# The token copies kept in row order, their low half subtracted on VectorE, and the shared expert's down weights loaded last

## Chip, cores and metric

One core of one Trainium2 chip runs the program. The metric is the device time of one execution in microseconds; of the kernel before there are three.

## What is computed

Two transformer blocks run one after the other on one sequence of 256 tokens with 1024 features, all in fp32. The change lies in the middle of the first block: in its mixture of 64 experts, between the norm and the first expert. Cut to that, the reference is:

```python
h2 = modulate(rms_norm(x, norm2_g), shift2, scale2)
scores = sigmoid(h2 @ w_router)                       # 256 x 64
choice = scores + router_bias                         # 4 of 8 groups, then 8 of 64 experts
_, eidx = top_k(where(emask, choice, NEG), 8)
wts = take_along_axis(scores, eidx, 1); wts = wts / sum(wts) * 2.5
routed = sum over experts e of swiglu(h2[rows of e], w_gate_e[e], w_up_e[e], w_down_e[e]) * wts
y = routed + swiglu(h2, w_gate_sh, w_up_sh, w_down_sh)  # the shared expert
x = x + gate2 * y
```

## The kernel before

Tokens lie in two blocks of 128 partitions (`TB` = 2). The program is one hand-written instruction list per engine, tied by semaphores: every engine takes its own list strictly in the order of the code, and so does the queue of SyncE, which issues nearly all weight loads. Precision is kept by splitting an fp32 operand into a high part (fp32r, a copy on ScalarE) and a low part (the difference, a subtraction on VectorE) and adding the products.

The stretch of the change, engine by engine:

- VectorE finishes the attention output, normalises `h` for block 0 and then block 1 (L1318, L1707; each raises `h_ready`), and then waits for ScalarE's sigmoids of the router scores. `route(b)` (L1716 to L1744) is a chain of some twenty small operations for each block that ends in the chosen experts. After `route(1)` it raises `rt_sel`, waits for TensorE's counts (`rt_pos`), forms the row numbers (L1749 to L1756) and `pick_first` (L1395), the 0/1 matrices that gather the rows of the first four experts.
- ScalarE copies the transposed tokens out of PSUM (`tok_turned`, L1156), makes the high half of the tokens as they lie in token order (`tok_high`, L1151, which writes into `xt_hi` and raises `tok_hi`), and takes the sigmoids (`scores`, L1161).
- GpSimd makes the low half of the same copy (L781, into `xt_lo`, raising `xt_lo`). These copies are called `tok[0]` and `tok[1]`. They are laid out in 8 chunks of 128 features each: chunk c holds the features c, c + 8, c + 16 and so on, so that the read of `h` steps over 8 values (`h_chunks`) and a chunk is contiguous in the copy.
- TensorE transposes `h` (L1996), multiplies by the router weights (L2647), writes zeros into the four accumulators (`zero_sums`, L2161), does six of the eight chunks of the shared expert's first piece (L2190), and only then waits for the choice of experts (`rt_sel`) for the counts (L2655 to L2662), the last two chunks, some small products (L2667 to L2670), and `fill` (L2227). `fill` gathers rows: a chunk of `tok` is the stationary operand, `pick` the moving one, 8 products a call and 56 calls in the whole expert phase; the first four calls stand ahead of the first expert.
- Then 28 turns of one or two pairs of experts follow (`body`): gate and up (L2252), two fills, scatter of the turn before (L2289), transposes (L2262), down (L2277). Expert weights go through a ring of two places; a load of the ring waits until TensorE has used the place (`used_gu`, `y_ps`), and the third load also until VectorE has written the order of the experts (`ordered`).

The shared expert's six products ahead of the choice stand behind one wait for all of its weights, `pe.wait_ge(sh_in, 64)` at L2651: four loads, each adding 16. The four are two of 1 MB for gate and up (L629) and two of 0.5 MB for down (L632). The down weights themselves are used for the first time in turn 3 (`sh_down`, L2210). The four loads and the first two loads of the ring stand in SyncE's list like this:

```python
for k, n in enumerate(("w_gate_sh", "w_up_sh")):
    sp.dma_start(g_sh[:, k, :, :], ...).then_inc(sh_in, 16)
sp.wait_ge(in_["mods"], 512)
for k in range(2):
    sp.dma_start(d_sh[k], a["w_down_sh"][0][k * P:(k + 1) * P, :]).then_inc(sh_in, 16)
sp.wait_ge(M.lo_g, 2 * (G_WO + 1) + 2)
load_gate_up(0, (E - 1, E - 2))
```

Of the kernel before, what the change touches and what calls it, by code (L numbers as in the profile page):

```python
# [35 lines left out]
P = 128  # L36
# [91 lines left out]
def build(nc, a, out):  # L128
    ctx = ExitStack()
    with ctx:  # L130
# [299 lines left out]
        def cols(m):  # L430
# [5 lines left out]
        tok = [t[:, :, :].rearrange("p c t -> p (c t)").rearrange("p (b c n) -> p b c n", b=TB, c=DC)  # L436
               for t in (xt_hi, xt_lo)]
# [17 lines left out]

        h_chunks = h[:, :, :].rearrange("p b (n c) -> p b c n", c=DC)
# [31 lines left out]
        def _(sp):  # L488
# [141 lines left out]
            sp.wait_ge(in_["mods"], 512)  # L630
            for k in range(2):
                sp.dma_start(d_sh[k], a["w_down_sh"][0][k * P:(k + 1) * P, :]).then_inc(sh_in, 16)  # L632
# [5 lines left out]
            load_pair_down(1, (E - 3, E - 4))  # L638
            sp.dma_start(final_g, a["final_g"].rearrange("(o n) -> o n", o=1).to_broadcast([P, D])).then_inc(in_["gains"], 16)
# [67 lines left out]
        def _(pool):  # L707
# [71 lines left out]
            for b in range(TB):  # L779
                pool.wait_ge(tok_hi, b + 1)  # L780
                pool.tensor_tensor(tok[1][:, b, :, :], h_chunks[:, b, :, :], tok[0][:, b, :, :].bitcast(F32), ALU.subtract)\  # L781
                    .then_inc(M.xt_lo, 2)
# [20 lines left out]
        def _(act):  # L803
# [344 lines left out]
            def tok_high(b):  # L1148

                act.wait_ge(h_ready, 4 + b + 1)  # L1150
                act.activation(tok[0][:, b, :, :], h_chunks[:, b, :, :], ACT.Copy).then_inc(tok_hi, 1)  # L1151

            def tok_turned(q):

                act.wait_ge(M.xt_ps, 8 + q + 1)
                act.activation(quarter(tok_t, q), quarter_bank(0, q), ACT.Copy).then_inc(M.xt_hi, 1)  # L1156
# [6 lines left out]
            act.wait_ge(M.used_g, 2 * (G_WO + 1) + 2)  # L1163
            tok_turned(0)
            tok_turned(1)
            tok_high(0)
# [3 lines left out]
            tok_high(1)  # L1170
# [117 lines left out]
        def _(dve):  # L1288
# [415 lines left out]
            for b in range(TB):  # L1704
                roots(1, b)
                link(scaled(h[:, b, :], x[:, b, :], b, gain2))
                dve.tensor_tensor(h[:, b, :], h[:, b, :], shift2, ALU.add).then_inc(h_ready, 1)  # L1707
            dve.wait_ge(in_["rbias"], 16)
# [38 lines left out]
            route(1).then_inc(rt_sel, 1)  # L1747
            dve.wait_ge(rt_pos, 1)
# [34 lines left out]
            def over():  # L1783
                dve.wait_ge(summed, N_TURN)
                for b in range(TB):
                    ins = dve.tensor_tensor(h_chunks[:, b, :, :], tok[0][:, b, :, :].bitcast(F32),
                                            tok[1][:, b, :, :].bitcast(F32), ALU.add)
                ins.then_inc(h_again, 1)
                transposed(0, OV, 4)
                dve.wait_ge(w_back, 1)  # L1790
                dve.tensor_copy(w_over, bank(4)[:, 0:P].rearrange("p (b e) -> p b e", b=TB)).then_inc(w_there, 1)
                dve.wait_ge(w_there, 1)
                gated_phase("over", weight=w_over)
                dve.wait_ge(OV.used_d, E + 1)
# [191 lines left out]
        def _(pe):  # L1986
# [226 lines left out]
            def sparse_phase():  # L2213
                def fill(n):
# [8 lines left out]
                    for i in range(2):  # L2223
                        c = 2 * (n % 4) + i
                        for k in range(2):
                            for b in range(TB):
                                last = pe.matmul(fill_bank(n)[:, i * 4 * ROWS:(i + 1) * 4 * ROWS], tok[k][:, b, c, :],  # L2227
                                                 pick[:, q % 2, b, :], start=k == 0 and b == 0 and i == 0,
                                                 stop=k == 1 and b == TB - 1, skip_group_check=True)
# [555 lines left out]
```

## Time and profile before

| what | us |
|---|---|
| median of three executions | 1334.78 |
| lowest, highest | 1333.16, 1342.87 |
| the profiled execution | 1334.78 |
| its span, first to last instruction | 1333.0 |
| TensorE busy in the span | 1224.7 |
| VectorE, ScalarE, GpSimd busy | 542.6, 446.4, 49.3 |

The profiled execution is also the median one; 1.8 us of it lie outside the span. All stretches below are given in microseconds from the start of the span. The stretch that the change touches runs from about 258 to 293; the expert turns run from 292.5 to about 768, then the second block's parts follow.

### The profile page before, as it was taken

To read this page: it belongs to the slowest core of one execution; us is meant where nothing else is said; L and a number is where in the kernel's file an instruction comes from. 1 tells how busy PE (TensorE), PEld (TensorE's weight loads), DVE (VectorE), ACT (ScalarE), POOL (GpSimd) and SP (SyncE) were. 2 spreads that over 40 slices of the span, in tenths; PEclk is the share of its full clock that TensorE was granted. 3 is DMA by queue.
4 is the path that set the end of the run, shared out by engine and by line. 5 is a ranking of instruction groups with operands and counts; after the bars stand their busy time and mean duration, and the time that the engine had idled before them with its cause. 6 is when DMAs were issued, how large, how long until landed. Compare 5 with 4: busy or idle time off the path is not lost.

```text
span 1333.0 us, 16395 instructions
## 1 busy us (share of the span) xinstructions
PE 1224.7 (92%) x6554; PEld 851.8 (64%) x6554; DVE 542.6 (41%) x808; ACT 446.4 (33%) x657; POOL 49.3 (4%) x68
## 2 busy tenths in 40 slices
PE   5999998898999899789999759999989987999998
PEld 3877776664445354344454237888879866788886
DVE  0555546642121022111121165554467545544444
ACT  1344445231111122111222034444345544433332
POOL 0000000010000000000000020200010001000000
PEclk9899999879999999899999879999989978899999
DMA  9996655757999999999999997465615106465540
GB/s 372 340 367 234 222 201 177 283 215 311 407 421 421 389 421 421 419 383 421 420 421 421 400 262 252 158 215 186 230 41 190 63 1 221 133 201 184 189 144 32
DMA packets 115314, 359.53 MB, mean 270 GB/s; under 512 B 15092, under 2 KB 62629, under 8 KB 84334
## 3 DMA queue, kind: packets, MB, share of 16 engines
q1 hardware_dynamic: 113520, 352.71, 70.1%
q0 software_dynamic: 320, 3.46, 0.7%
q10 hardware_dynamic: 1406, 2.42, 0.5%
q8 instruction: 47, 0.77, 0.2%
q14 instruction: 21, 0.17, 0.0%
HBM read 355.37 MB, written 4.50 MB: 270 GB/s over the span
## 4 chain that ended last, share of the span: by engine, by line
PE 80%; DMA 10%; DVE 5%; ACT 3%; issue 1%; SPq 1%; POOL 1%; DVEq 0%; POOLq 0%; ACTq 0%
PE bank L2009 29%; PE bank L2252 15%; PE bank L2149 9%; DMA ring<-in_w_up_e 8%; PE bank L2277 5%; PE bank L2096 4%; PE bank L2227 3%; PE bank L2289 2%; PE bank L2025 1%; PE bank L2360 1%; PE bank L2382 1%; DMA arena<-in_w_ada 1%; PE bank L2065 1%; DMA raw_g<-in_ffn_w_gu 1%; PE bank L2138 1%
## 5 line engine op out<-in xcount | busy, mean ns | idle before, releaser
L1303 DVE TENSOR_TENSOR g_lo<-raw_g,g_hi 128x2048 fp32r<-128x2048 f32 (+2 forms) x84 | 192.7, 2295 | 117.1 <-ACT g_hi L824 58.8
L2009 PE MATMUL bank<-g_hi,xt_hi 128*128 128x512 f32 (+1 forms) x576 | 234.1, 406 | 5.8 <-DVE xt_lo L1925 2.2
L2252 PE MATMUL bank<-ring,xg 128*64 128x512 f32 (+1 forms) x1152 | 205.7, 621 | 27.3 <-DMA ring<-in_w_up_e 27.2
L2009 PE MATMUL bank<-g_hi,xt_lo 128*128 128x512 f32 (+1 forms) x576 | 227.1, 394 | 0.0
L2009 PE MATMUL bank<-g_lo,xt_hi 128*128 128x512 f32 (+1 forms) x576 | 226.4, 393 | 0.0
L2252 PEld LDWEIGHTS bank<-ring,xg 128*64 128x64 f32 (+1 forms) x1152 | 64.8, 129 | 163.9 <-issue 159.2
L2009 PEld LDWEIGHTS bank<-g_hi,xt_hi 128*128 128x128 f32 x576 | 110.5, 192 | 35.1 <-issue 10.2
L2009 PEld LDWEIGHTS bank<-g_hi,xt_lo 128*128 128x128 f32 x576 | 109.8, 191 | 23.4
L2009 PEld LDWEIGHTS bank<-g_lo,xt_hi 128*128 128x128 f32 x576 | 110.2, 191 | 20.8
L2277 PE MATMUL bank<-ring,a_t 128*64 128x512 f32 (+1 forms) x576 | 103.6, 602 | 1.4 <-DVE pickT L1414 0.9
L826 ACT ACTIVATE g_hi<-raw_g 128x2048 fp32r<-128x2048 f32 (+3 forms) x42 | 78.2, 1865 | 78.5 <-PE bank L2009 40.3
L1461 DVE SCALAR_TENSOR_TENSOR arena<-arena,w_row_of,bank 128x256 f32<-128x256 f32 x28 | 13.5, 481 | 204.5 <-ACT arena L956 204.4
L824 ACT ACTIVATE g_hi<-raw_g 128x2048 fp32r<-128x2048 f32 x44 | 84.1, 1914 | 23.7 <-PE bank L2009 18.1
L956 ACT ACTIVATE arena<-bank 128x256 f32<-128x256 f32 x28 | 10.8, 384 | 223.2 <-PE bank L2252 223.2
L1446 DVE TENSOR_TENSOR y_lo<-bank,y_hi 128x512 fp32r<-128x512 f32 x56 | 38.7, 691 | 104.6 <-ACT y_hi L942 104.6
L1323 DVE TENSOR_TENSOR d_lo<-raw_d,d_hi 128x2048 fp32r<-128x2048 f32 x20 | 48.5, 2423 | 45.7 <-ACT d_hi L870 45.7
L2277 PEld LDWEIGHTS bank<-ring,a_t 128*64 128x64 f32 (+1 forms) x576 | 30.7, 126 | 53.7 <-issue 49.6
L2149 PE MATMUL bank<-d_hi,at_hi 128*128 128x512 f32 x160 | 62.5, 390 | 0.0
L2149 PE MATMUL bank<-d_hi,at_lo 128*128 128x512 f32 x160 | 62.3, 389 | 0.0
L2149 PE MATMUL bank<-d_lo,at_hi 128*128 128x512 f32 x160 | 62.2, 389 | 0.0
L942 ACT ACTIVATE y_hi<-bank 128x512 fp32r<-128x512 f32 x56 | 33.4, 597 | 71.5 <-PE bank L2277 71.5
L870 ACT ACTIVATE d_hi<-raw_d 128x2048 fp32r<-128x2048 f32 x20 | 38.3, 1917 | 52.6 <-PE bank L2149 52.6
(364 smaller groups left out, 1655.6 us busy)
## 6 DMA issues: line engine op xcount, KB each, us to landing
ring<-in_w_gate_e SPq DMA_DIRECT2D x64, 1024.0 KB, 14.1
ring<-in_w_up_e SPq DMA_DIRECT2D x64, 1024.0 KB, 18.1
ring<-in_w_down_e SPq DMA_DIRECT2D x64, 1024.0 KB, 17.1
raw_g<-in_ffn_w_gu SPq DMA_DIRECT2D x44, 1024.0 KB, 9.5
raw_g<-in_w_in SPq DMA_DIRECT2D x26, 1024.0 KB, 7.4
raw_d<-in_ffn_w_down SPq DMA_DIRECT2D x22, 1024.0 KB, 4.9
ada_d<-in_w_ada SPq DMA_DIRECT2D x16, 1024.0 KB, 7.1
raw_g<-in_w_out SPq DMA_DIRECT2D x8, 1024.0 KB, 5.1
```

What stands on the lines that cost most here:

```text
L824: act.activation(dst, raw_gated(g, u), ACT.Copy).then_inc(S.hi_g, 1)
L826: act.activation(g_hi[:, u, 0:cols], raw_dense(g, u)[:, 0:cols], ACT.Copy).then_inc(S.hi_g, 1)
L870: act.activation(d_hi[:, :], raw_d[:, d % 2, :], ACT.Copy).then_inc(S.hi_d, 1)
L1303: dve.tensor_tensor(lo, raw, hi.bitcast(F32), ALU.subtract).then_inc(S.lo_g, 1)
L1323: dve.tensor_tensor(d_lo[:, :], raw_d[:, d % 2, :], d_hi[:, :].bitcast(F32), ALU.subtract)\
L1446: dve.tensor_tensor(lo, bank(5 + m), hi.bitcast(F32), ALU.subtract).then_inc(y_v, 1)
L2009: last = pe.matmul(out_, src[s][:, c, b * P:(b + 1) * P], w((g_hi, g_lo)[m], i), start=start and i == 0 and k == 0, stop=stop and i == len ...
L2096: last = pe.matmul(bank(banks[m // 2])[:, (m % 2) * T:(m % 2 + 1) * T], (g_hi, g_lo)[w][:, u, c * 512 + m * P:c * 512 + (m + 1) * P], (xt_ ...
L2149: last = pe.matmul(bank(2 * b + m), a_hl[i][:, c, b * P:(b + 1) * P], d_hl[w][:, c * D + m * 512:c * D + (m + 1) * 512], start=False, stop ...
L2227: last = pe.matmul(fill_bank(n)[:, i * 4 * ROWS:(i + 1) * 4 * ROWS], tok[k][:, b, c, :], pick[:, q % 2, b, :], start=k == 0 and b == 0 and ...
L2252: last = pe.matmul(bank(4)[r, :].rearrange("p (g n) -> p g n", g=2), xg[:, s // 2 % 2, c, at_:at_ + r.stop - r.start], gate_up_raw(pair, j ...
L2277: last = pe.matmul(bank(5 + m)[r, :], a_t[:, c, r], down_raw(pair, j, c, m), start=c == 0, stop=c == 1, skip_group_check=True)
```

## The change

Four edits go together. The copies `tok` keep the token's own feature order, so ScalarE and the subtraction read and write contiguous rows, and `fill` takes its stationary operand with a step of 8 values (`c:D:DC`). The subtraction goes from GpSimd to VectorE, as `tok_rest(b)`: block 0 after the second norm, block 1 after `route(1)` and its `rt_sel`. ScalarE's `tok_high` stands ahead of the copies from PSUM. SyncE issues the two down loads of the shared expert (with the wait for `mods` in front of them) behind the first two loads of the ring. TensorE's list and its waits are the same, but for the step.

```diff
--- before.py
+++ after.py
@@ -433,8 +433,7 @@
 
         HALF = {k: (0 if k == 2 else 2 if k == 4 else 4 if k == 9 else 6) for k in (2, 4, 9, 11)}
 
-        tok = [t[:, :, :].rearrange("p c t -> p (c t)").rearrange("p (b c n) -> p b c n", b=TB, c=DC)
-               for t in (xt_hi, xt_lo)]
+        tok = [t[:, :, :].rearrange("p c t -> p (c t)").rearrange("p (b n) -> p b n", b=TB) for t in (xt_hi, xt_lo)]
 
         def score(b):
             return rt[:, (12 + b) * E:(13 + b) * E]
@@ -452,8 +451,6 @@
         def xg_pair(n):
 
             return xg[:, n // 4 % 2, 2 * (n % 4):2 * (n % 4) + 2, :].rearrange("p c r -> p (c r)")
-
-        h_chunks = h[:, :, :].rearrange("p b (n c) -> p b c n", c=DC)
 
         def pair_bank(c):
             return bank(c // 2)[:, c % 2 * T:(c % 2 + 1) * T]
@@ -627,15 +624,15 @@
 
             for k, n in enumerate(("w_gate_sh", "w_up_sh")):
                 sp.dma_start(g_sh[:, k, :, :], a[n][0].rearrange("(p c) n -> p c n", c=DC)).then_inc(sh_in, 16)
-            sp.wait_ge(in_["mods"], 512)
-            for k in range(2):
-                sp.dma_start(d_sh[k], a["w_down_sh"][0][k * P:(k + 1) * P, :]).then_inc(sh_in, 16)
             sp.wait_ge(M.lo_g, 2 * (G_WO + 1) + 2)
             load_gate_up(0, (E - 1, E - 2))
             load_pair_down(0, (E - 1, E - 2))
             sp.wait_ge(M.used_g, 2 * (G_WO + 1) + 2)
             load_gate_up(1, (E - 3, E - 4))
             load_pair_down(1, (E - 3, E - 4))
+            sp.wait_ge(in_["mods"], 512)
+            for k in range(2):
+                sp.dma_start(d_sh[k], a["w_down_sh"][0][k * P:(k + 1) * P, :]).then_inc(sh_in, 16)
             sp.dma_start(final_g, a["final_g"].rearrange("(o n) -> o n", o=1).to_broadcast([P, D])).then_inc(in_["gains"], 16)
             sp.wait_ge(ordered, 1)
             for _, places, load, _, _ in TURNS[2:]:
@@ -776,10 +773,6 @@
             pool.wait_ge(in_["n1"], 16)
             pool.dma_start(n_dram, n_one.unsqueeze(0).to_broadcast([64, NH, NR])).then_inc(in_["nw"], 16)
             block_roots(1)
-            for b in range(TB):
-                pool.wait_ge(tok_hi, b + 1)
-                pool.tensor_tensor(tok[1][:, b, :, :], h_chunks[:, b, :, :], tok[0][:, b, :, :].bitcast(F32), ALU.subtract)\
-                    .then_inc(M.xt_lo, 2)
             double_roots()
 
             pool.wait_ge(in_["nb"], 256)
@@ -1148,7 +1141,7 @@
             def tok_high(b):
 
                 act.wait_ge(h_ready, 4 + b + 1)
-                act.activation(tok[0][:, b, :, :], h_chunks[:, b, :, :], ACT.Copy).then_inc(tok_hi, 1)
+                act.activation(tok[0][:, b, :], h[:, b, :], ACT.Copy).then_inc(tok_hi, 1)
 
             def tok_turned(q):
 
@@ -1161,13 +1154,13 @@
                 act.activation(score(b), score_bank(b), ACT.Sigmoid).then_inc(rt_sc, 1)
 
             act.wait_ge(M.used_g, 2 * (G_WO + 1) + 2)
+            tok_high(0)
             tok_turned(0)
             tok_turned(1)
-            tok_high(0)
+            tok_high(1)
             scores(0)
             tok_turned(2)
             tok_turned(3)
-            tok_high(1)
             scores(1)
             sh_silu(0, 0)
             sparse_phase()
@@ -1705,6 +1698,13 @@
                 roots(1, b)
                 link(scaled(h[:, b, :], x[:, b, :], b, gain2))
                 dve.tensor_tensor(h[:, b, :], h[:, b, :], shift2, ALU.add).then_inc(h_ready, 1)
+
+            def tok_rest(b):
+
+                dve.wait_ge(tok_hi, b + 1)
+                dve.tensor_tensor(tok[1][:, b, :], h[:, b, :], tok[0][:, b, :].bitcast(F32), ALU.subtract).then_inc(M.xt_lo, 2)
+
+            tok_rest(0)
             dve.wait_ge(in_["rbias"], 16)
 
             def sel01(b):
@@ -1745,6 +1745,7 @@
 
             link(route(0))
             route(1).then_inc(rt_sel, 1)
+            tok_rest(1)
             dve.wait_ge(rt_pos, 1)
             dve.scalar_tensor_tensor(out=od[:, 2:3], in0=bank(7)[:, 192:193], scalar=QROWS + 0.5, in1=od[:, 4:5],
                                      op0=ALU.is_lt, op1=ALU.max)
@@ -1783,8 +1784,7 @@
             def over():
                 dve.wait_ge(summed, N_TURN)
                 for b in range(TB):
-                    ins = dve.tensor_tensor(h_chunks[:, b, :, :], tok[0][:, b, :, :].bitcast(F32),
-                                            tok[1][:, b, :, :].bitcast(F32), ALU.add)
+                    ins = dve.tensor_tensor(h[:, b, :], tok[0][:, b, :].bitcast(F32), tok[1][:, b, :].bitcast(F32), ALU.add)
                 ins.then_inc(h_again, 1)
                 transposed(0, OV, 4)
                 dve.wait_ge(w_back, 1)
@@ -2224,7 +2224,7 @@
                         c = 2 * (n % 4) + i
                         for k in range(2):
                             for b in range(TB):
-                                last = pe.matmul(fill_bank(n)[:, i * 4 * ROWS:(i + 1) * 4 * ROWS], tok[k][:, b, c, :],
+                                last = pe.matmul(fill_bank(n)[:, i * 4 * ROWS:(i + 1) * 4 * ROWS], tok[k][:, b, c:D:DC],
                                                  pick[:, q % 2, b, :], start=k == 0 and b == 0 and i == 0,
                                                  stop=k == 1 and b == TB - 1, skip_group_check=True)
                     last.then_inc(ga_ps, 1)
```

SyncE's queue, between the loads of the shared expert (`w_gate_sh`, `w_up_sh`, `w_down_sh`) and the first read of the experts' order. Before:

```order
L629 DMA arena<-in_w_gate_sh 128x2048
L629 DMA arena<-in_w_up_sh 128x2048
L632 DMA arena<-in_w_down_sh 128x1024
L632 DMA d_sh_52<-in_w_down_sh 128x1024
L603 DMA ring<-in_w_gate_e 128x2048 x2
L603 DMA ring<-in_w_up_e 128x2048 x2
L612 DMA ring<-in_w_down_e 128x2048 x2
L603 DMA ring<-in_w_gate_e 128x2048 x2
L603 DMA ring<-in_w_up_e 128x2048 x2
L612 DMA ring<-in_w_down_e 128x2048 x2
L639 DMA final_row<-in_final_g 128x1024
```

And in the changed kernel:

```order
L626 DMA arena<-in_w_gate_sh 128x2048
L626 DMA arena<-in_w_up_sh 128x2048
L600 DMA ring<-in_w_gate_e 128x2048 x2
L600 DMA ring<-in_w_up_e 128x2048 x2
L609 DMA ring<-in_w_down_e 128x2048 x2
L600 DMA ring<-in_w_gate_e 128x2048 x2
L600 DMA ring<-in_w_up_e 128x2048 x2
L609 DMA ring<-in_w_down_e 128x2048 x2
L635 DMA arena<-in_w_down_sh 128x1024
L635 DMA d_sh_52<-in_w_down_sh 128x1024
L636 DMA final_row<-in_final_g 128x1024
```

The two loads of `w_down_sh` moved behind the twelve ring loads of 1 MB each.

VectorE's list in the changed kernel, at the end of the norm and at the end of `route(1)` (`rows_in` are the row numbers, `pick` the first 0/1 matrices):

```order
L1311 SCALAR_TENSOR_TENSOR h_tok<-x_res,stats,arena 128x1024
L1700 TENSOR_TENSOR h_tok<-h_tok,arena 128x1024
L1705 TENSOR_TENSOR xt_lo<-h_tok,xt_hi 128x1024
L1723 TENSOR_TENSOR arena<-arena 128x64
...
L1744 TENSOR_SCALAR arena<-arena 128x64
L1705 TENSOR_TENSOR xt_lo<-h_tok,xt_hi 128x1024
L1750 SCALAR_TENSOR_TENSOR od<-bank_7,od 128x1
L1752 SCALAR_TENSOR_TENSOR od<-bank_7,od 128x1
L1755 SCALAR_TENSOR_TENSOR rows_in<-bank_7,arena 128x64 x2
```

The two rows that write `xt_lo` are new there; before, they stood in GpSimd's list and nothing else of VectorE's list was different.

## Rows read from the trace of the kernel before

**Rows 1.** The page's chain that ended last, shares of the span by line.

```profile
PE bank L2009 29%; PE bank L2252 15%; PE bank L2149 9%; DMA ring<-in_w_up_e 8%; PE bank L2277 5%; PE bank L2096 4%; PE bank L2227 3%; PE bank L2289 2%; PE bank L2025 1%; PE bank L2360 1%; PE bank L2382 1%; DMA arena<-in_w_ada 1%; PE bank L2065 1%; DMA raw_g<-in_ffn_w_gu 1%; PE bank L2138 1%
```

**Rows 2.** The chain in order of time, 225 to 330: start us, us, what.

```profile
285.49 6.20 PE bank L2227 x32
...
292.52 7.02 PE bank L2252 x32
```

**Rows 3.** Timeline, TensorE, 274 to 284: start, us, instruction, count, [idle before <- releaser].

```profile
274.26 1.91 PE L2161 MATMUL bank<-zeros 128*128 128x512 bf16 x4
...
275.96 3.33 PE L2190 MATMUL bank<-arena,tok_t 128*128 128x256 f32 x12
...
281.77 0.43 PE L2655 MATMUL bank<-arena,con 128*128 128x64 f32 x2 [2.47 <-DVE arena L1744]
...
282.91 1.13 PE L2190 MATMUL bank<-arena,tok_t 128*128 128x256 f32 x4
```

**Rows 4.** Timeline, VectorE, ScalarE and GpSimd, 262 to 281.

```profile
262.36 1.23 DVE L1707 TENSOR_TENSOR h_tok<-h_tok,arena 128x1024 f32<-128x1024 f32 x1
...
266.20 2.08 ACT L1151 ACTIVATE xt_hi<-h_tok 128x1024 fp32r<-128x1024 f32 x1
268.43 2.86 POOL L781 TENSOR_TENSOR xt_lo<-h_tok,xt_hi 128x1024 fp32r<-128x1024 f32 x1 [4.42 <-ACT xt_hi L1151]
...
269.61 1.76 DVE L1723 TENSOR_TENSOR arena<-arena 128x64 f32<-128x64 f32 x1 [3.02 <-ACT arena L1161]
...
274.03 2.57 DVE L1740 TENSOR_SCALAR arena<-arena 128x64 f32<-128x64 f32 x1
...
274.50 0.22 ACT L1161 ACTIVATE arena<-bank 128x64 f32<-128x64 f32 x1 [0.94 <-PE bank L2647]
...
277.63 0.23 DVE L1723 TENSOR_TENSOR arena<-arena 128x64 f32<-128x64 f32 x1
...
280.51 0.20 DVE L1740 TENSOR_SCALAR arena<-arena 128x64 f32<-128x64 f32 x1
```

**Rows 5.** Timeline, SyncE's queue: DMA issues, 259 to 261.

```profile
259.21 0.96 SPq L612 DMA_DIRECT2D ring<-in_w_down_e  x2
260.22 2.13 SPq L639 DMA_DIRECT2D final_row<-in_final_g  x1
```

**Rows 6.** Line L632, the two loads issued at 234.8 and 235.3: issue to landing.

```profile
DMA to landing us min/median/max: 9.8/10.2/10.7
```

**Rows 7.** Line L612, the two down loads issued at 259.21 and 259.67: issue to landing.

```profile
DMA to landing us min/median/max: 22.7/23.6/24.6
```

**Rows 8.** DMA issues, 260.2 to 260.5: KB, us from issue to landing.

```profile
final_row<-in_final_g SPq DMA_DIRECT2D x1, 512.0 KB, 25.4
```

**Rows 9.** Windows of 1 us, TensorE: stretch, length, busy (x), granted clock, DMA share, GB/s.

```profile
276.00:277.00 1.00, 1.00 (x4) 0.50 0.96 401
277.00:278.00 1.00, 1.00 (x6) 0.94 1.03 426
...
284.00:285.00 1.00, 1.00 (x8) 0.50 0.10 41
...
290.00:291.00 1.00, 1.00 (x7) 0.61 0.00 0
```

**Rows 10.** Timeline, TensorE's weight loads, 230 to 236: `h_tok` read with a step of 8.

```profile
230.64 0.97 PEld L1996 LDWEIGHTS bank<-con,h_tok 128*128 128x128 f32 x8 [3.00 <-DVE h_tok L1673]
```

**Rows 11.** The same view and engine, 203 to 206: `att` read contiguously.

```profile
203.64 1.02 PEld L2620 LDWEIGHTS bank<-con,att 128*128 128x128 f32 x8
```

**Rows 12.** Timeline, TensorE, fills at two clocks.

```profile
287.42 0.63 PE L2227 MATMUL bank<-pick,xt_lo 128*128 128x256 f32 x2
...
287.84 0.63 PE L2227 MATMUL bank<-pick,xt_hi 128*128 128x256 f32 x2
...
291.05 0.40 PE L2227 MATMUL bank<-pick,xt_hi 128*128 128x256 f32 x2
...
291.29 0.40 PE L2227 MATMUL bank<-pick,xt_lo 128*128 128x256 f32 x2
```

## The prediction

> **What bounds the kernel now.** I read the page first, then the chain of waits in order of time, then the timeline of each engine from 257 to 293 us, and last the DMA landings and the granted clock of that stretch. The chain by line [rows 1] is nearly all TensorE: its dense products and the experts' products. The experts' loads are the one other large item. The stretch that the change touches is short, but the chain crosses it, and what happens in it moves all that follows: the first turn begins at 292.52 [rows 2], and the third load of the ring may start only after that turn has used its place. So each microsecond won or lost ahead of 292.5 is won or lost at the end, unless something else is waiting. I find nothing there that would take it up: loads 0 and 1 have landed by 284.3 (below), and all later loads are released by TensorE.
>
> Inside the stretch the chain goes through VectorE's routing to the counts at 281.77 [rows 3], then through the four fills from 285.49 on and the first turn [rows 2]. The timeline of TensorE shows that it had finished six chunks of the shared expert at 275.96 + 3.33 = 279.29 and stood idle for 2.47 us until the routing (DVE L1744) was done [rows 3]. So the routing is the limit now, by 2.5 us, and the shared expert's chunks are next.
>
> **What the moved subtraction gives.** In VectorE's rows [rows 4] one and the same operation takes two very different times: L1723 takes 1.76 us in block 0 and 0.23 in block 1; L1740 takes 2.57 in block 0 and 0.20 in block 1. Each long one lies within or at the end of a subtraction on GpSimd (268.43 to 271.29; the second began at 273.70 and took 2.84). That is 1.53 + 2.37 = 3.9 us of routing that goes when GpSimd's two subtractions go. Not all of it can be had: route(0) starts at 269.61 as before and would end at 277.6 - 3.9 = 273.7, but route(1) needs the second sigmoid, which ends at 274.72 [rows 4] behind TensorE. So route(1) starts at 274.77 in place of 277.63 and ends 2.86 us earlier, at 278.9. The counts are then held by the chunks until 279.29 in place of 281.77: 2.5 us gained, if nothing else changed.
>
> The new work is covered. A subtraction of 128 x 1024 on VectorE I price by L1707, 1.23 us. Block 0's runs at about 266.6 to 267.8, where VectorE idles 3.02 us before 269.61 [rows 4]. Block 1's stands between route(1) and the wait for the counts, where VectorE idled until TensorE's counts came back, about 1.3 us (281.7 to 283.0); what is queued behind it are the row numbers and pick_first. With that cover gone it would cost 1.2 us, no more. ScalarE's copy, 2.08 us with a stepped read, becomes at most that, and about half by its contiguous copies; block 0's now stands ahead of the first PSUM copy, where ScalarE waits for the transposes of the h that it copies: those must run first, about 1.2 us (8 of them take 0.97 [rows 10]). If it did not shrink, it would push the scores by 2.08 - 1.2 = 0.9 us, which the wait below would hide.
>
> **What the moved loads cost.** TensorE's list still waits at L2651 for all four loads of the shared expert before the six chunks. Before, the last was issued at 235.3 and had landed 10.7 us later, at 246.0 [rows 6], 30 us before TensorE asked for it. Now the two down loads stand behind twelve ring loads of 1 MB. The queue works first come, first served by these rows: of the last two ring loads one was issued at 259.21 and landed 22.7 us later, at 281.9; the next was issued at 259.67 and landed 24.6 later, at 284.3; the final gain of 0.5 MB was issued at 260.22 and landed 25.4 later, at 285.6 [rows 5, 7, 8]. So 1 MB takes 2.4 us and 0.5 MB some 1.25. The two down loads now take the place of that last one: issued at 260.2, landing at 285.6 and 286.8. TensorE, which is through with the zeros at about 276.2, waits until 286.8, and everything behind it in its list waits too: the six chunks, the counts, the row numbers, the fills, the first turn. The 2.5 us won on the routing vanish in this wait, and VectorE's new work is covered twice.
>
> The sum, from 286.8 on. The six chunks are 12 products. Of the 12 before [rows 3], the first 1.1 us ran at a granted clock of 0.5, the lower level (1.2 GHz), the other 2.2 us at 1.0 (2.4 GHz) [rows 9]; with a full-clock pace of f that is 1.1 / 2f + 2.2 / f = 12, so f is 0.23 us, and 0.46 at half (the 1.13 us for the last four, with their end, agree). TensorE has been idle for 10 us by 286.8, so I expect it to resume at half. The clock came back at about 277.05 [rows 9], 2.8 us after the zero products had begun at 274.26 [rows 3]; with the fills, which began at 285.1, it came back only near 290.8 [rows 9], 5.7 us later. All 12 at the full clock are 2.8 us, all at half 5.5. I take 2.8 us at half for six of them and 1.4 at full: 4.2 us, which is the nearest row's. The counts then start at 291.0 in place of 281.77: +9.2 us.
>
> From the counts to the first turn the kernel before took 10.7 us (281.77 to 292.5), with the clock at half from 284.0 to 290.8 [rows 9]. In that time 24 of the 32 products of the fills ran at 0.21 us each, the last 8 at 0.12 (the steps between their starts, 0.42 and 0.24 for two) [rows 12]. If the clock holds now, since TensorE is busy up to the counts and does not idle 2.47 us ahead of them, the fills take 3.8 us and not 6.2: 2.4 less. If it falls again as before, nothing is saved. I take 1.7 less, nearer to a clock that holds. The sum is 9.2 - 1.7 = +7.5 us. Its ends: +5.4 (chunks at 2.8 us, fills at full clock) and about +13 (chunks 5.5 us, the counts, last fills and what lies between at half too, worth another 2.6 us). On the profiled execution, which is the median one, 1334.8 + 7.5 = 1342.3 us.
>
> **The stepped weights.** Each of the 448 products of the fills now loads weights of 128 columns that lie 32 bytes apart. The trace has such loads: the transposes of h take the same step. At the full clock 8 of them took 0.97 us [rows 10]; 8 with contiguous weights took 1.02 [rows 11]. That is one every 0.11 us by (0.97 - 0.19)/7, and a fill's product takes 0.12. So I put the step at nothing. Its bounds: nothing below, since contiguous loads are already hidden behind the products; above, 0.21 in place of 0.12 each, if the loads went at the pace of the low clock.
>
> The Trainium skill (Advanced Engine Details and Errata, SBUF Cachelines) says that SBUF is read in lines of 16 bytes and that an access which goes to a new line each time pays a penalty. A step of 32 bytes does that for every value; by this rule the weight loads are slower, and the next paragraph but one gives what they would cost. The rows of the transposes do not agree with it for weight loads at a pace of 0.11 us.
>
> **Rivals.** First, on the other side: the down loads are there in time. If the 16 rings did not keep the order of issue, or the two small loads slipped in between the large ones before 276, TensorE would not wait, and the gain of 2.5 us on the routing would stand: 1332.3 us. For it: the loads' 0.5 MB need only 1.25 us each. Against it: landings follow the order of issue one by one 2.4 us apart, and the final gain, as small and issued right there, came last. It decides from the point where the last down load lands before 281.8; I give it 0.05.
>
> Second, the stepped weights cost time. 448 x 0.09 us is 40 us of TensorE. Line L2227 has 3% of the chain, 40 us [rows 1], of 448 x 0.12 = 54 that it takes in all, so three quarters lie on the path: +30 us on top of the 7.5, 1372 us. Against it stand the transposes; 0.06.
>
> Third, the low clock lasts from 286.8 until the first turn: +13 us, 1347.8. For it: up to 277.0 it was at half [rows 9] though TensorE had been busy with transposes and router products since h was ready. Against: it came back 2.8 us after the zero products, and here the chunks come first; 0.10.
>
> The forecast itself has 0.79. That the change does not do what it says has no room: the order of SyncE's and VectorE's lists shows both moves.
>
> **How the numbers follow.** A measurement of this kernel tells about 1% from no change, 13.3 us. The forecast and the first rival lie within 1%; the second is slower; the third lies on the edge, half and half. With 0.01 or so for noise that is slower 0.12, same 0.86, faster 0.02. The range goes from 1336 (the lower end of the sum, 1340.2, with some microseconds for the executions' own spread, which was 1333 to 1343 before) to 1349 (the third rival and a little more); it leaves out the first two rivals.
>
> **What would show it.** Right: in the changed profile TensorE's first product of L2190 starts at about 286.8 with some 10 us idle before it, released by the DMA of w_down_sh; that load lands some 26 us after issue; the routing ends at about 279; L1723 and L1740 of block 0 take about 0.2 us; the first turn begins at about 300; the fills' products stay at 0.12 us, and the length from the first turn to the end is as before. Wrong: L2190 starts at 276 (then the first rival), the fills' products are spaced wider at full clock (the second), or the turns themselves have become longer or shorter.

## Result, and the profile after

The changed kernel takes 1376.57 us (median of 4 runs, 1374.15 to 1377.81) where the kernel before takes 1333.97 (4 runs, 1329.23 to 1342.87): ratio 1.031, 95% interval 1.025 to 1.037. It is slower by 42.6 us. The forecast was 1342.3, with a range up to 1349: wrong. What came is the second rival, that the stepped weights cost time. Executions of one and the same kernel can lie some 9 us apart here, and two traces of one kernel of the experiments (e4 and e8) show where: one line of the second block, far from the change, took 45.8 us from its first product to its last in the one and 37.2 in the other, with a granted clock of 0.70 and of 0.84 from 1054 to 1110 us.

```profile
L2367 PE MATMUL bank<-arena x32: 376/556/792, 1054.4 to 1100.2; 64*128 64x256 f32 x32
L2367 PE MATMUL bank<-arena x32: 376/377/792, 1053.8 to 1091.0; 64*128 64x256 f32 x32
```

The chain by line of the changed kernel, from the page, answers to [rows 1]:

```profile
span 1373.8 us, 16392 instructions
...
PE bank L2009 28%; PE bank L2252 15%; PE bank L2149 9%; PE bank L2227 7%; PE bank L2277 6%; PE bank L2096 4%; PE bank L2289 3%; DMA ring<-in_w_up_e 2%; DMA d_sh<-in_w_down_sh 2%; PE bank L2025 1%; PE bank L2360 1%; PE bank L2190 1%; PE bank L2382 1%; DMA arena<-in_w_ada 1%; PE bank L2065 1%
```

Two lines are to be seen. The fills (L2227) have gone from 3% of the chain to 7%, and the waits for the ring's loads from 8% to 2%. A new item of 2% is the wait for the down loads.

The chain in time, up to the first turn, answers to [rows 2]:

```profile
262.52 23.93 DMA d_sh<-in_w_down_sh
...
286.50 4.84 PE bank L2190 x12
...
294.24 7.70 PE bank L2227 x32
...
302.77 7.02 PE bank L2252 x32
```

The first turn begins at 302.77, 10.25 us later than before. From there to the end it is 1373.8 - 302.8 = 1071.0 us, and before it was 1333.0 - 292.5 = 1040.5, which is 30.5 us more. This larger part of the loss lies inside the turns, where the change seemed to touch nothing but the step of an operand. The last scatter shows it (times in ns as shortest, median and longest, then first and last start in us), in the kernel before and then in the changed one:

```profile
L2289 PE MATMUL bank<-y_lo,pickT x112: 387/395/402, 318.6 to 775.0; 128*128 128x512 f32 x112
L2289 PE MATMUL bank<-y_lo,pickT x112: 387/393/400, 330.1 to 816.4; 128*128 128x512 f32 x112
```

The turns, from the first one's start to the last scatter, take 513.6 us where they took 482.5, which is 31.1 more; what lies behind them takes 557.4 for 558.0. The 32 products of the first four fills show the price: 7.70 us where [rows 2] has 6.20, and this time at the full clock.

TensorE's timeline around the wait and the first fills (start, us, products; in brackets the idle time and what ended it) answers to [rows 3, 12]:

```profile
274.44 1.49 PE L2161 MATMUL bank<-zeros 128*128 128x512 bf16 x3 [0.22 <-issue]
286.50 4.84 PE L2190 MATMUL bank<-arena,tok_t 128*128 128x256 f32 x12 [10.56 <-DMA d_sh<-in_w_down_sh]
291.17 0.33 PE L2655 MATMUL bank<-arena,con 128*128 128x64 f32 x2
...
295.04 0.64 PE L2227 MATMUL bank<-pick,xt_hi 128*128 128x256 f32 x2
295.52 0.65 PE L2227 MATMUL bank<-pick,xt_lo 128*128 128x256 f32 x2
```

The wait ahead of the six chunks is there as forecast, released by w_down_sh. The fills advance by 0.48 us for two products, 0.24 each; in [rows 12] it was 0.12 each at the full clock. The weight loads of that line with the high half (the low half reads alike), shortest, median and longest in ns, in the changed kernel and then in the one before:

```profile
L2227 PEld LDWEIGHTS bank<-pick,xt_hi x224: 312/337/344, 294.0 to 774.8; 128*128 128x128 f32 x112
```

```profile
L2227 PEld LDWEIGHTS bank<-pick,xt_hi x224: 186/189/337, 285.1 to 730.1; 128*128 128x128 f32 x112
```

The median has gone from 189 to 337 ns, in both halves. The minimum is what to look at: before it was 186, and now no load is under 312, so this is no matter of the clock. The chain inside the turns, a turn of the changed kernel and then one of the kernel before, shows what that makes:

```profile
496.95 6.87 PE bank L2252 x32
503.81 2.13 PE bank L2227 x8
508.46 1.93 PE bank L2227 x8
513.97 6.87 PE bank L2252 x32
```

```profile
489.41 6.87 PE bank L2252 x32
496.27 1.15 PE bank L2227 x8
499.93 0.95 PE bank L2227 x8
504.52 7.00 PE bank L2252 x64
```

The gate and up products (L2252) are the same 6.87 us. The two fills take 4.06 us where they took 2.10, and the turn 17.0 where it took 15.1. Here, where no transfer is waited for, the step is paid in full.

VectorE's rows answer to [rows 4]. They are the two operations that were long beside GpSimd, in block 0, and the two new subtractions:

```profile
266.33 1.22 DVE L1705 TENSOR_TENSOR xt_lo<-h_tok,xt_hi 128x1024 fp32r<-128x1024 f32 x1
...
269.37 0.23 DVE L1723 TENSOR_TENSOR arena<-arena 128x64 f32<-128x64 f32 x1 [1.82 <-ACT arena L1154]
...
272.25 0.20 DVE L1740 TENSOR_SCALAR arena<-arena 128x64 f32<-128x64 f32 x1
...
278.57 1.22 DVE L1705 TENSOR_TENSOR xt_lo<-h_tok,xt_hi 128x1024 fp32r<-128x1024 f32 x1
```

This part went as forecast: 0.23 and 0.20 us where 1.76 and 2.57 stood, and the routing ends at 278.65. Nothing came of it in this kernel, since TensorE was waiting until 286.5.

### The profile page after: what moved, and what is told of

The parts are those of the page before. It is cut to its first block, busy times and chain, and to the rows that moved or that the text cites. A ratio compares the mean times of both kernels' runs of the same rounds, so it can differ in the third digit from the quotient of the medians.

```text
span 1373.8 us, 16392 instructions
## 1 busy us (share of the span) xinstructions
PE 1271.6 (93%) x6551; PEld 900.1 (66%) x6554; DVE 540.8 (39%) x810; ACT 444.5 (32%) x657; POOL 43.6 (3%) x66
## 4 chain that ended last, share of the span: by engine, by line
PE 85%; DMA 6%; DVE 4%; ACT 3%; issue 1%; SPq 1%; POOL 1%; DVEq 0%; POOLq 0%; ACTq 0%
PE bank L2009 28%; PE bank L2252 15%; PE bank L2149 9%; PE bank L2227 7%; PE bank L2277 6%; PE bank L2096 4%; PE bank L2289 3%; DMA ring<-in_w_up_e 2%; DMA d_sh<-in_w_down_sh 2%; PE bank L2025 1%; PE bank L2360 1%; PE bank L2190 1%; PE bank L2382 1%; DMA arena<-in_w_ada 1%; PE bank L2065 1%
## 5 line engine op out<-in xcount | busy, mean ns | idle before, releaser
L2252 PE MATMUL bank<-ring,xg 128*64 128x512 f32 (+1 forms) x1152 | 202.2, 605 | 13.5 <-DMA ring<-in_w_up_e 11.8
L2252 PEld LDWEIGHTS bank<-ring,xg 128*64 128x64 f32 (+1 forms) x1152 | 62.9, 127 | 148.1 <-issue 145.5
L2227 PE MATMUL bank<-pick,xt_hi 128*128 128x256 f32 x224 | 77.1, 426 | 0.2 <-DVE over_i L1451 0.2
L2227 PEld LDWEIGHTS bank<-pick,xt_hi 128*128 128x128 f32 x224 | 63.5, 332 | 20.0 <-issue 19.7
L2227 PE MATMUL bank<-pick,xt_lo 128*128 128x256 f32 x224 | 72.4, 405 | 0.0
L2227 PEld LDWEIGHTS bank<-pick,xt_lo 128*128 128x128 f32 x224 | 64.9, 338 | 0.0
L929 ACT ACTIVATE xg<-bank 128x512 f32<-128x512 f32 x56 | 33.5, 597 | 91.4 <-PE bank L2227 91.4
## 6 DMA issues: line engine op xcount, KB each, us to landing
ring<-in_w_down_e SPq DMA_DIRECT2D x64, 1024.0 KB, 12.8
```

The costliest lines, as they stand in the source:

```text
L2252: last = pe.matmul(bank(4)[r, :].rearrange("p (g n) -> p g n", g=2), xg[:, s // 2 % 2, c, at_:at_ + r.stop - r.start], gate_up_raw(pair, j ...
```

## Experiments

My theory after the result: the fills' stepped weights cost 0.12 us per product, and TensorE's wait for the down loads costs about 9 us; the two are independent. Rivals: the turns have become longer because of the loads (other traffic, ring a few microseconds out of step), or the step is cheap by itself and the fills are slow for another reason. The line numbers of kernels with the chunk helper are 7 higher for VectorE, ScalarE and TensorE than in the changed kernel (L2197 for L2190, L2234 for L2227, L2259 for L2252). In e6, e7 and e10 an inserted line adds one more behind it, and in e9 they are 6 higher.

### The loads back in place, the step kept

```diff
             sp.dma_start(g_sh[:, k, :, :], ...).then_inc(sh_in, 16)
+            sp.wait_ge(in_["mods"], 512)
+            for k in range(2):
+                sp.dma_start(d_sh[k], ...).then_inc(sh_in, 16)
             sp.wait_ge(M.lo_g, 2 * (G_WO + 1) + 2)
...
-            sp.wait_ge(in_["mods"], 512)
-            for k in range(2):
-                sp.dma_start(d_sh[k], ...).then_inc(sh_in, 16)
```

> The changed kernel with the two down loads of the shared expert issued again ahead of the ring loads; the stepped weights, the subtraction on VectorE and ScalarE's order stay. Theory A (the step of 8 values slows each fill's product from 0.12 to 0.24 us and costs about 30 us in the turns, and the late loads cost about 10 us ahead of the first turn, and the two add up): the first product of L2190 starts at about 276 again, the first turn at about 292 in place of 302.8, the fills' products stay 0.24 us apart, and the time is 1376.6 - 10.5 = about 1366 us. Theory B (the late loads are behind most of the 41 us, since they shift the loads of the ring and the turns wait for them): about 1336 us, with the fills' products at 0.24 us hidden behind DMA waits.

Measured: 1363.26 us (4 runs), ratio 1.021 (1.016 to 1.025). TensorE's timeline:

```profile
274.32 3.26 PE L2190 MATMUL bank<-arena,tok_t 128*128 128x256 f32 x12
277.42 0.34 PE L2655 MATMUL bank<-arena,con 128*128 128x64 f32 x2
...
288.95 7.09 PE L2252 MATMUL bank<-ring,xg 128*64 128x512 f32 x32
```

The wait is gone and the counts start at 277.42, yet the kernel is still 28.6 us slower than the one before on the same chip (1334.65). So the late loads cost 1.031 - 1.021, some 14 us with an interval of about 9 either way; in the traces the first turn begins at 288.95 for 302.77, which is 13.8 us. I had expected it at about 292. It begins 3.6 us ahead of the kernel before, and the turns, 512.7 us to the last scatter, stay long: the rival that blames the loads for the turns is out.

### Contiguous chunks, the loads late

```diff
-                act.activation(tok[0][:, b, :], h[:, b, :], ACT.Copy)...
+                act.activation(tok_w[0][:, b], h_w[:, b], ACT.Copy)...
...
-                                last = pe.matmul(..., tok[k][:, b, c:D:DC],
+                                last = pe.matmul(..., tok_chunk(k, b, c),
```

Here `h_w` steps over 8 values of h and `tok_w` is contiguous, as in the kernel before; VectorE's subtraction reads h the same way, and its sum at the end of the turns writes it so.

> The changed kernel with the copies laid out in contiguous chunks again (ScalarE and VectorE read h with a step of 8, the fills' weights are contiguous); the late down loads, VectorE's subtraction and ScalarE's order stay. Theory A: fills' products 0.12 us apart at the full clock, L2190 still waits until about 286.5, the first turn starts at about 299, and the time is the prediction's 1341 to 1343 us. Theory B (the layout is not what costs): above 1365 us. A third possibility: the stepped read makes VectorE's subtraction as slow as it was on GpSimd (2.8 us), which the wait for the down loads would hide.

Measured: 1341.09 us (4 runs), ratio 1.004 (1.000 to 1.009). Its timeline:

```profile
287.58 4.89 PE L2197 MATMUL bank<-arena,tok_t 128*128 128x256 f32 x12 [9.76 <-DMA d_sh<-in_w_down_sh]
292.31 0.33 PE L2662 MATMUL bank<-arena,con 128*128 128x64 f32 x2
...
299.96 5.37 PE L2259 MATMUL bank<-ring,xg 128*64 128x512 f32 x24
```

This is the kernel that my forecast described, with the one term that I had put at nothing really at nothing (and with slower copies, 2.1 and 2.0 us, which the wait covers). The first turn begins at 299.96; I had written "about 300", and 1342.3 for the time. That it fits so closely is in part luck: the wait and the six chunks end 1.3 us later than forecast, and the stretch behind the counts gains 3.1 us where I had counted 1.7. The traced run is the longest of the four, 1347.98 us, and its excess lies behind the turns: the turns take 479.8 us, what follows 566.4 where the kernel before has 558.0. The wait was understood; the step was not.

### Both undone

The two edits above together.

> Both undone: contiguous chunks and the down loads ahead of the ring loads; what is left of the change is the subtraction on VectorE and ScalarE's copy ahead of the PSUM copies. If GpSimd's subtraction was what made L1723 and L1740 long (3.9 us, of which 2.5 to be had), the counts start at about 279.3 in place of 281.8 and the time is about 2.5 us under the kernel before, some 1331.5 us (0.2%, at the edge of what five rounds tell). If VectorE's own stepped subtraction lies on the path after route(1), the gain shrinks to 1 to 2 us. Rival: no gain, since TensorE's clock falls in another place; then within 1 us of the kernel before.

Measured: 1331.62 us (6 runs, 1327.18 to 1336.46), ratio 0.997 (0.993 to 1.001). What is left of the change, the subtraction on VectorE and ScalarE's order, can't be told from no change by these runs. In the trace the gain is there: the counts start at 279.67 for 281.77 and the first turn at 287.83 for 292.52. A small price takes a part of it: ScalarE's copy, stepped again, takes 2.15 us ahead of the first copy from PSUM, and TensorE's router products wait 0.68 us for it.

### How far apart: 2 values, 4 values

```diff
+        STEP = 2
+        tok_w = [t.rearrange("p b (g n j) -> p b g n j", g=DC // STEP, j=STEP) for t in tok]
+        def tok_chunk(k, b, c):
+            lo = c // STEP * P * STEP
+            return tok[k][:, b, lo + c % STEP:lo + P * STEP:STEP]
```

STEP is 2 in the one and 4 in the other; the loads are in their old place in both.

> The down loads in place, the copies laid out so that a fill's weights lie 2 values (8 bytes) apart. If the cost comes from touching a new line of 16 bytes with each value, as the Trainium skill has it (Advanced Engine Details and Errata, SBUF Cachelines), two values share a line and the fills' products are 0.12 us apart, weight loads 189 ns, time as the run with both undone (1331 to 1334 us). If any step other than 1 turns off a faster way of loading fp32r weights, it is 0.24 us and 337 ns as with 8, and about 1366 us.

> Down loads in their old place, weights of the fills 4 values (16 bytes) apart. Theory (every value of a column walk on its own 16-byte line is slow): as the step of 8, LDWEIGHTS of L2234 about 337 ns, a product every 0.24 us, one time of about 1363. Rival (the cost grows with the distance between values): a duration between those of 2 (198 ns) and 8 (337 ns), products 0.15 to 0.20 apart, 1345 to 1355.

Measured: 1336.41 us with 2 values (8 bytes) from one neighbour to the next, 1365.26 us with 4 (16 bytes), one run each. The first lies above the 1331 to 1334 expected; e8 times that kernel again. The weight loads, which decide here, of step 2 and of step 4:

```profile
L2234 PEld LDWEIGHTS bank<-pick,xt_hi x224: 193/195/332, 281.5 to 725.0; 128*128 128x128 f32 x112
```

```profile
L2234 PEld LDWEIGHTS bank<-pick,xt_hi x224: 308/330/338, 282.4 to 761.8; 128*128 128x128 f32 x112
```

Median 189 ns contiguous, 195 at a step of 2, 330 at 4, 337 at 8. Between 2 and 4 there is a cliff, and from 4 to 8, twice the distance, 7 ns more. A price that grows steadily with the distance is out. The Trainium skill (Advanced Engine Details and Errata, SBUF Cachelines) states lines of 16 bytes, and that at least two hits on a line are needed to hide the memory's latency. These runs agree with it: at a step of 2 a line holds two of the values, at 4 and at 8 one. They don't show the length of the line: a limit at 8 bytes of distance would give the same four numbers, and a step of 3 values, which could tell, was not run.

### Why the transposes had shown nothing

```diff
-                        ins = pe.transpose(bank(base + q)[:, i * P:(i + 1) * P], h[:, b, 4 * (q % 2) + i:D:DC], ident)
+                        ins = pe.matmul(bank(base + q)[:, i * P:(i + 1) * P], h[:, b, 4 * (q % 2) + i:D:DC], ident,
+                                        start=True, stop=True)
```

The kernel of the third experiment, with the transposes made ordinary fp32 products. The operands, their step and their result are the same. That the loaded operand of a transpose is the data and not the identity can be seen in the kernel before, where the data of one line have 96 columns and the identity 128:

```profile
L2407 PEld LDWEIGHTS bank<-con,arena x16: 123/126/129, 1022.2 to 1023.8; 128*96 128x96 f32 x16
```

> Both undone as in e3, and the transposes of h in L2003 done as ordinary products with the identity as moving operand: the same stationary columns, 8 values apart, without transpose mode. Theory (the transposes took no more because transpose mode loads its operand in another way): weight loads that were 185 to 226 ns at the full clock become about 337 ns or more, and 8 of them take 2 us or more where they took 0.97. Rival (the fills are slow for another reason, fp32r or what they wait for): they stay under 250 ns each. An ordinary fp32 product may by itself take more than a transpose, so the weight load's own duration decides, not the group's.

Measured: the loads take 312/336/340 ns (before 185/226/337). TensorE's weight loads in the stretch of h, one below the other with the contiguous ones of the router (here L2655):

```profile
267.00 3.89 PEld L2003 LDWEIGHTS bank<-con,h_tok 128*128 128x128 f32 x16 [6.74 <-issue]
270.80 1.94 PEld L2655 LDWEIGHTS bank<-arena,tok_t 128*128 128x128 f32 x16
272.66 3.89 PEld L2003 LDWEIGHTS bank<-con,h_tok 128*128 128x128 f32 x16
276.45 1.94 PEld L2655 LDWEIGHTS bank<-arena,tok_t 128*128 128x128 f32 x16
```

And the stretch of [rows 10], which begins at the full clock as it did there:

```profile
231.00 6.28 PEld L2003 LDWEIGHTS bank<-con,h_tok 128*128 128x128 f32 x26 [3.00 <-DVE h_tok L1673]
```

An ordinary fp32 product has two loads in the record, so 8 products show 16. L2655 is of the same kind (8 products, 16 loads) and contiguous: 0.12 us a load. L2003 steps over 8 values: 0.24. In [rows 10] loads of these same columns took 0.11 in transpose mode, and 26 loads in 6.28 us are again 0.24. The mode is what differed, and a row in that mode says nothing of the fills. What the engine does otherwise in it, these runs do not show. The kernel took 1341.61 us in one run, of which nothing is read here.

### Only the wait moved

```diff
-                sp.dma_start(d_sh[k], ...).then_inc(sh_in, 16)
+                sp.dma_start(d_sh[k], ...).then_inc(in_["c"], 16)
...
-            pe.wait_ge(sh_in, 64)
+            pe.wait_ge(sh_in, 32)
             sh_chunks(0, 0, range(6))
...
+                pe.wait_ge(in_["c"], 48)
```

The second experiment's kernel (contiguous chunks, loads late); the last line stands in `sh_down`, ahead of the first products that use the down weights.

> Contiguous chunks, down loads late as in the changed kernel, but counted on another semaphore, which only the down products of turn 3 wait for; the six chunks wait for gate and up alone. Theory (the loads cost only through the wait in front of the six chunks): L2197 starts at about 276.5 and not 287.6, first turn at about 288, the time is that of e3, 1331.6, some 9 us under e2. Rival (the late loads cost bandwidth of the ring, or land after the ring and delay turn 0): 1336 to 1341.

Measured: 1327.62 us (12 runs), ratio 0.995 (0.993 to 0.998), against 1.004 in e2. The six chunks start without a wait:

```profile
277.58 2.99 PE L2197 MATMUL bank<-arena,tok_t 128*128 128x256 f32 x12
280.57 0.44 PE L2663 MATMUL bank<-arena,con 128*128 128x64 f32 x2
...
288.73 5.80 PE L2260 MATMUL bank<-ring,xg 128*64 128x512 f32 x26
```

The loads land as late as before (23.9 us after issue) and cost nothing. So it was never the transfer, only a wait that asks for four loads where the next work needs two. The rival of 1336 to 1341 is out. The first turn begins at 288.73 for the 288 expected. With the loads late and their wait out of the way, what is left of the change gains 0.5%, which e3's runs could not show.

### The step of 2, timed

The kernel of e4 once more, in more runs.

> The kernel of e4 in five rounds: down loads in their old place, weights 2 values apart. It keeps the routing's gain and the cheap copies. Theory: its first turn began at 286.4 where that of before began at 292.5, so up to 6 us under before, 1328 to 1331, ratio 0.995 to 0.998. Rival (the gain is lost in the turns, by weight loads of 198 in place of 190 ns): ratio 1.000 to 1.003.

Measured: 1326.94 us (10 runs, 1326.05 to 1337.88), before 1334.18 (21 runs), ratio 0.994 (0.991 to 0.997). That is 7 us under the kernel before, a little below the 1328 to 1331 expected, and the lowest median of the study; the ratios of e7 and e10 lie within its interval. Its timeline:

```profile
274.84 3.30 PE L2197 MATMUL bank<-arena,tok_t 128*128 128x256 f32 x12
277.98 0.33 PE L2662 MATMUL bank<-arena,con 128*128 128x64 f32 x2
...
281.36 0.40 PE L2234 MATMUL bank<-pick,xt_hi 128*128 128x256 f32 x2
281.60 0.40 PE L2234 MATMUL bank<-pick,xt_lo 128*128 128x256 f32 x2
...
285.66 7.09 PE L2259 MATMUL bank<-ring,xg 128*64 128x512 f32 x32
```

The first turn begins 6.9 us earlier than in [rows 2]. Of that, 1.1 lies ahead of the chunks (274.84 for 275.96) and another 2.7 between them and the counts (277.98 for 281.77, less the 1.1). The other 3.1 come after the counts: the fills run at the pace of the full clock, 0.12 us apart, where 24 of the 32 took 0.21 [rows 12]; TensorE no longer idles 2.47 us in front of the counts. ScalarE's and VectorE's copies at this step take 1.18 and 1.22 us, as contiguous ones.

### Half of the fills stepped

The first experiment's kernel, with the low half of the token copies in contiguous chunks:

```diff
+        def tok_chunk(k, b, c):
+            return tok[0][:, b, c:D:DC] if k == 0 else tok[1][:, b, c * P:(c + 1) * P]
```

> Down loads in their old place; only the high half of the fills' weights (224 of 448 products) is 8 values apart, the low half contiguous. 224 x 0.12 = 26.9 us more of TensorE's time, half of the 53.8 that cost about 32 (e1 against e3). Theory (waits for the ring's loads, 25.6 us before, take up the first part, to some 14 us, and what is beyond is paid in full): 10 to 13 us over e3, 1339 to 1344. Rival (every slow product costs three fifths of its extra time, wherever it lies): 16 us over, 1344 to 1348. The high half's LDWEIGHTS should be 332 to 338 ns and the low half's 189; TensorE's wait for the ring between 11 and 26 us.

Measured: 1341.39 us (4 runs), ratio 1.006 (1.004 to 1.008). The fills alternate, 0.48 us for the two stepped products and 0.24 for the two others:

```profile
282.97 0.65 PE L2233 MATMUL bank<-pick,xt_hi 128*128 128x256 f32 x2
283.46 0.40 PE L2233 MATMUL bank<-pick,xt_lo 128*128 128x256 f32 x2
```

TensorE's total wait for the ring's loads (us, times, longest) with no, half and all of the fills stepped, from the views of the waits of e3, e9 and e1:

```profile
PE bank L2259 <- DMA ring<-in_w_up_e: 25.6, 8, 9.0
```

```profile
PE bank L2258 <- DMA ring<-in_w_up_e: 14.0, 3, 6.5
```

```profile
PE bank L2252 <- DMA ring<-in_w_up_e: 11.2, 3, 5.5
```

| stepped products | extra TensorE time | wait for the ring | turns, to the last scatter | span | time by ratio to before |
|---|---|---|---|---|---|
| 0 | 0 | 25.6 | 480.4 | 1326.2 | 0.997 |
| 224 | 26.9 | 14.0 | 493.1 | 1339.0 | 1.006 |
| 448 | 53.8 | 11.2 | 512.7 | 1358.6 | 1.021 |

The extra time is 0.12 us times the count. The wait gives back 11.6 us for the first half and 2.8 for the second; the first half lengthens the span by 12.8 us and the second by 19.6. So the slack in the turns takes up the first part, as the theory had it. By the timed ratios alone the first half costs 0.88%, 11.7 us, with an interval of some 6 us either way, and that does not exclude the 16 us of the rival. The turns do: in the seven traces whose fills load contiguous weights or weights 2 values apart (e2, e3, e4, e6, e7, e8, e10) they take 479.3 to 481.7 us, in the three with all fills stepped by 4 or 8 values 512.7 to 513.6, and here 493.1, so that the first half costs 11.4 to 13.8 us and the second half about 20. The late loads leave no mark on the turns: 479.3 to 480.5 us in e2, e7 and e10. Extra time less the shorter waits makes 15.3 and 39.4 us, and the spans say 12.8 and 32.4. The rest, 2.5 and 7.0 us, fits a TensorE clock that stays up longer when TensorE idles less (granted 0.92, 0.97 and 0.98 from 480 to 580 us in the three), but this was not tried by itself.

### Step of 2 and the wait moved

The kernel of e7 with STEP = 2.

> Weights 2 values apart as in e8, down loads late as in the changed kernel, with the wait for them moved to the first down products that use them as in e7. Theory (neither gives what the other has: with the step of 2 nothing waits for the down loads in their old place, so moving them gives nothing): 1325 to 1329, as e8. Rival (with two loads fewer ahead of the ring, the first turns' loads land 2.5 us earlier and the waits of TensorE for the ring shrink by as much at the first one): 1323 to 1325.

Measured: 1327.10 us (6 runs), ratio 0.995 (0.994 to 0.997); TensorE waits 25.6 us for the ring, 26.7 in e8. Putting the loads back (e8) and moving their wait (here) don't add up: each takes the same wait away. The rival of 1323 to 1325 is out, and e8 and e10 are equal within their intervals.

## Why the prediction was wrong

- **The wait at L2651: right.** Forecast 286.8 with some 10 us idle; 286.50 and 10.56. The landings were forecast for 285.6 and 286.8, from a queue that works in order; they came at 284.9 and 286.4. Two errors offset each other in this: the second load was issued at 262.5 and not at 260.2, and it took 23.9 us for the 26.6 forecast.
- **The six chunks: right, a little short.** 4.2 us forecast, 4.7 until the counts, which started at 291.17 for 291.0. The clock needed longer to come back: the granted clock was 0.50 at 288 and 0.73 in the microsecond from 290, so it rose some 4 us after the first chunk, and I had read 2.8 from [rows 9].
- **The fills' gain of 1.7: right in kind, too small, and then overrun.** In e2, where the weights are contiguous, the time from the counts to the first turn is 7.65 us where it was 10.75, a gain of 3.1: the clock holds all the way. In the changed kernel the same stretch takes 11.6 (291.17 to 302.77), because of the step, and the granted clock was 1.00 there from 294 on, which leaves nothing of the third rival.
- **"So I put the step at nothing": this is the step that failed.** The price is 0.12 us for each of 448 products, not 0. I had taken it from the transposes [rows 10], and they load in transpose mode; e6 shows the same columns at 0.24 without it. I named a bound of 0.09 per product and a rule against me, and dismissed both on one row of another kind. e1 against e3 puts the cost of the step at 1.021 - 0.997, some 32 us, and their turns differ by 32.3; between the changed kernel and the one before it is 31.1.
- **The size of the second rival: right by two errors.** 448 x 0.09 = 40 us, three quarters on the path, gave +30. Measured it is 448 x 0.12 = 53.8, and three fifths of that shows in the time. The price was too low, for its upper end was the pace of the low clock, and the load is slower than that; the share on the path was too high, for I took it from the chain and not from the waits that a longer turn fills up.
- **The first rival's 2.5 us: too small.** With the loads in time and cheap weights the gain is 7 us (e8), most of what is missing being the clock behind the counts. The forecast counted the clock as a gain for its own case, and forgot it in this one.
- **The range** ended at the third rival and left a case of +30 outside, at 0.06. With no row of an ordinary product with stepped weights to go by, that case deserved more.

## What to carry to other kernels

A layout that makes the writers' side contiguous moves the step to the readers: count how often each side runs. Here two copies and two subtractions that gained about 1 us each stood against 448 weight loads at +0.12. If both sides matter, a step of 2 fp32 values gives both, as e8 shows. Take the price of an operand's pattern only from an instruction of the same mode and the same role, and where there is none keep the full upper bound in the range. Where a load is moved back, look at what each wait asks for: a semaphore that counts four loads makes the earliest user wait for the last.

## What the runs showed of the hardware

- A weight load whose 128 columns lie 16 or 32 bytes apart takes 330 to 337 ns (median), and such loads follow each other every 0.24 us at either level of the clock. In e6 one and the same line shows it. The columns are the length of the stretch, the busy time of TensorE, its weight loads, VectorE, ScalarE and GpSimd, then the granted clock, the DMA share and GB/s:

```profile
269.00:270.00 1.00, 1.00 (x6) 1.00 (x5) 1.00 (x2) 0.67 (x2) 0.00 (x0) 0.50 0.97 410
272.00:273.00 1.00, 1.00 (x9) 1.00 (x9) 0.00 (x0) 1.00 (x1) 0.00 (x0) 1.00 0.98 410
```

  The granted clock is 0.50 (1.2 GHz) in the one and 1.00 (2.4 GHz) in the other. The 16 loads from 267.00, at the lower level until about 270.7, took 3.89 us, and so did the 16 from 272.66.
- The same step costs the transposes nothing that can be seen at the full clock, 0.11 us a load [rows 10], where contiguous ones took (1.02 - 0.19)/7 = 0.12 [rows 11].
- A read with a step of 8 values costs the elementwise engines too: ScalarE's copy of 128 x 1024 takes 2.1 us, and 1.06 when contiguous; VectorE's subtraction 2.0, and 1.22. With a step of 2 they take 1.18 and 1.22.
